# Hybrid attention encoder: two projections walked together behind each residual update, and gate projections moved into the last attention heads

**Trace summary.** The page is one execution under the profiler, slowest core; times in us unless marked ns, Lnnn a source line. Parts: engine busy times, 40 slices in busy tenths (PEclk is TensorE's granted clock), DMA queues, the critical chain, the costliest instruction groups (busy, mean ns, idle before and its releaser), DMA issues.

```text
span 2735.4 us, 46601 instructions
## 1 busy us (share of the span) xinstructions
PE 2524.6 (92%) x17836; PEld 2386.7 (87%) x17836; DVE 1464.2 (54%) x2248; ACT 799.4 (29%) x1432; POOL 827.2 (30%) x335
## 2 busy tenths in 40 slices
PE   8799999999989899999788999899999898999996
PEld 7679889988978799999787898798889787999995
DVE  5761564364564845245757515635645548354276
ACT  4442122244334311111224421223433342111112
POOL 3113223212423234344321132132224232444342
PEclk9999999999999899999999999999999899999997
DMA  4112112222212122222221121132232121222222
GB/s 143 41 48 81 53 49 87 67 87 82 85 60 91 53 80 85 85 84 85 70 78 42 55 81 47 49 93 76 74 97 78 58 90 54 85 86 85 85 86 81
DMA packets 65687, 204.73 MB, mean 75 GB/s; under 512 B 7936, under 2 KB 16000, under 8 KB 65360
## 3 DMA queue, kind: packets, MB, share of 16 engines
q10 hardware_dynamic: 47808, 174.08, 20.6%
q1 hardware_dynamic: 17680, 27.90, 3.1%
HBM read 190.93 MB, written 11.03 MB: 74 GB/s over the span
## 4 chain that ended last, share of the span: by engine, by line
PE 79%; DVE 10%; DVEq 6%; issue 3%; ACT 1%; DMA 0%; SPq 0%; ACTq 0%
PE job L356 67%; PE outp L404 4%; PE scores L384 3%; DVE rstd L1040 3%; DVEq L1067 2%; PE turn L394 1%; PE scores L277 1%; DVEq L1103 1%; DVE arena L1031 1%; PE job L365 1%; DVE rstd L1048 1%; DVEq L1205 1%; DVE x L1068 1%; DVEq L1046 1%; PE job L559 0%
## 5 line engine op out<-in xcount | busy, mean ns | idle before, releaser
L356 PE MATMUL job<-arena,w_hi 128*128 128x288 f32 (+1 forms) x9984 | 1796.5, 302 | 25.5 <-DVE small L1368 5.2
L356 PEld LDWEIGHTS job<-arena,w_hi 128*128 128x128 f32 x9984 | 1484.5, 191 | 67.3 <-issue 29.0
L659 POOL TENSOR_TENSOR w_lo<-raw,w_hi 128x1024 fp32r<-128x1024 f32 x331 | 827.0, 2499 | 1876.2 <-ACT w_hi L678 1876.2
L356 PE MATMUL job<-arena,w_lo 128*128 128x288 f32 (+1 forms) x4992 | 1080.7, 296 | 0.0
L356 PEld LDWEIGHTS job<-arena,w_lo 128*128 128x128 f32 x4992 | 813.2, 190 | 0.0
L678 ACT ACTIVATE w_hi<-raw 128x1024 fp32r<-128x1024 f32 x331 | 349.6, 1056 | 1076.1 <-PE job L356 896.4
L1014 DVE TENSOR_TENSOR tmp<-job,rstd 128x576 f32<-128x576 f32 x70 | 52.9, 756 | 288.9 <-PE job L356 288.4
L404 PEld LDWEIGHTS outp<-probT,v 128*128 128x128 f32 x992 | 129.0, 191 | 66.5 <-ACT probT L771 53.6
L404 PE MATMUL outp<-probT,v 128*128 128x128 f32 x992 | 150.9, 283 | 31.0 <-DVE arena L1111 22.0
L277 PE MATMUL scores<-q,const 128*128 128x288 f32 (+1 forms) x296 | 98.6, 469 | 69.4 <-ACT q L739 60.1
L1003 DVE CAST arena<-tmp 128x576 fp32r<-128x576 f32 x64 | 151.5, 2366 | 4.7
(11 more groups left out here) (150 smaller groups left out, 1754.2 us busy)
## 6 DMA issues: line engine op xcount, KB each, us to landing
raw<-in_w ACTq DMA_DIRECT2D x332, 512.0 KB, 3.6
bias<-in_bias SPq DMA_DIRECT2D x16, 256.0 KB, 2.7
x<-in_x SPq DMA_DIRECT2D x4, 576.0 KB, 8.9
cs<-in_rope SPq DMA_DIRECT2D x4, 576.0 KB, 4.7
out_o_bandk<-k SPq DMA_DIRECT2D x8, 288.0 KB, 2.9
out_o_bandv<-tmp SPq DMA_DIRECT2D x8, 288.0 KB, 3.1
out_y<-x SPq DMA_DIRECT2D x1, 2304.0 KB, 6.9
bias<-in_mem SPq DMA_DIRECT2D x8, 256.0 KB, 3.8
```

Of the source, the lines that this page charges most:

```text
L356: mm = pe.matmul(ps[0:m, po:po + nn], w[:, s, c:c + m], x[:, k, so:so + nn], start=(k == 0 and w is WHI and x is hl[0]), stop=(k == kt - 1 ...
L659: nc.gpsimd.tensor_tensor(WLO[:, u % RING, :], RAWS[:, u % RAW, :], WHI[:, u % RING, :].bitcast(F32), ALU.subtract).then_inc(lo_done, 1)
```

**Starting point.**

| | before |
|---|---|
| time, median of 3 runs | 2757.44 us (2749.91 to 2758.75) |
| the profiled execution's own time | 2737.19 us |
| its span | 2735.4 us |
| TensorE matmul busy | 2524.6 us (92%) |
| VectorE busy | 1464.2 us (54%) |
| ScalarE busy / GpSimd busy | 799.4 us (29%) / 827.2 us (30%) |
| mean granted TensorE clock | 0.968 |

**Task.**

```python
def rms_norm(x, g):
    y = xf * lax.rsqrt(jnp.mean(xf * xf, axis=-1, keepdims=True) + EPS)
    return (y * g)
def trunk_layer(x, ...):
    u = rms_norm(x, P['g_pre_mix'][l])
    zq, zkv, zpe, rq, rk, rv, rg, cq, ck, cv, zg = split_cols(einsum('bsd,de->bse', u, P['w_in'][l]))
    ...                                       # A latent attention (8 heads), B retention (4), C band attention (8)
    br_a, br_b, br_c = o_a @ w_br_a, y_b @ w_br_b, o_c @ w_br_c
    gates = jax.nn.sigmoid(zg + P['b_gate'][l])            # 3 x D_MODEL columns
    merged = gates[:, :, 0] * br_a + gates[:, :, 1] * br_b + gates[:, :, 2] * br_c
    x = x + rms_norm(merged @ w_out, P['g_post_mix'][l])
    u = rms_norm(x, P['g_pre_mem'][l])
    x = x + rms_norm(memory_attend(u, mem_k, mem_v, w_mem_q, w_mem_o), P['g_post_mem'][l])
    u = rms_norm(x, P['g_pre_ff'][l])
    h = jnp.square(jax.nn.relu(u @ P['w_up'][l]))
    x = x + rms_norm(h @ P['w_down'][l], P['g_post_ff'][l])
```

**Patch.**

1. At the pre-memory, pre-MLP and next-layer updates (and at the start) TensorE walks two projections together, `project_pair`, where it walked one; the sums of squares for the next layer are made within that pair and not at the end of the layer.
2. Memory attention: keys and values of head 1 as well as head 0 are projected before the queries, and the queries of heads 0 and 1 are the pair. The first head's items have no projections between them, only the turning of head 1's values.
3. Two of the eight gate projections of the latent branch go between the items of its last head, and two of the band branch between those of its last pair of heads (`gates_last`). In the retention branch four gates are made ahead instead of one; they are kept in `GATES_EARLY`.

```diff
+def gates_last(plan_at, feed_at, groups, per_group, stride, steps):
+    g0 = (groups - 1) * per_group
+    for i in range(2 * KT):
+        feed_at.setdefault((g0 + i * stride // 3, i * stride % 3), []).append(groups)
+    for step, off in enumerate(steps):
+        plan_at.setdefault(g0 + off, []).append((groups, step))
+gates_last(PLAN_MLA, FEED_MLA, MLA_HEADS, NQ, 1, (3, 4))
+gates_last(PLAN_BAND, FEED_BAND, BAND_HEADS // 2, 2 * NQ, 2, (5, 9))
 PLAN_MEM = plan(MEM_HEADS, NQ, (0, 1, 2, 0))
-MEM_FIRST = 3
-PLAN_MEM[-1] = PLAN_MEM[-1][MEM_FIRST:] + [(1, 0)]
-PLAN_MEM[0].remove((1, 0))
+PLAN_MEM[-1] = [(0, 3)]
+for _i, _step in ((0, 0), (0, 3), (1, 1)):
+    PLAN_MEM[_i].remove((1, _step))
+MEM_FIRST = [(0, 0), (0, 1), (1, 0), (0, 2), (1, 1)]
...
+        GATES_EARLY = TMP[:, 0], COS, SIN, Q[:, 0]
...
+                def project_pair():
+                    jobs = [(unit(), slot()) for _ in range(2)]
+                    for k in range(KT):
+                        stat(k, KT)
+                        wait_ready()
+                        for s, ps in jobs:
+                            for w, x in ((WHI, U_HL[0]), (WHI, U_HL[1]), (WLO, U_HL[0])):
+                                for po, nn, so in HALVES:
+                                    mm = pe.matmul(ps[:, po:po + nn], w[:, s, k * P:(k + 1) * P], x[:, k, so:so + nn],
+                                                   start=(k == 0 and w is WHI and x is U_HL[0]),
+                                                   stop=(k == KT - 1 and w is WLO))
+                            if k == KT - 1:
+                                mm.then_inc(job_done, 1)
...
+                def gates():
+                    for _ in range(2):
+                        yield from project_by_k(unit(), KT, U_HL)
+                        yield
...
-                project(unit(), KT, U_HL, each_ready=1)
-                for after in (None, None, latent_stats((0, QR), (1, QR)), latent_stats((2, QR)), None):
+                project_pair()
+                for after in (None, latent_stats((0, QR), (1, QR)), latent_stats((2, QR)), None):
                     project(unit(), KT, U_HL, amid=after)
...
-                branch(last_output_split)
+                branch(last_output_split, ahead=2)
...
-                        filler = j == 0 or p + 1 < RET_HEADS // 2
...
-                        if filler:
-                            project(unit(), KT, U_HL)
+                        project(unit(), KT, U_HL)
                         wait_ready()
                         plain(ONES, rstd2[:, :])
-                branch(wait_ready, ahead=1)
+                for _ in range(2):
+                    project(unit(), KT, U_HL)
+                branch(wait_ready, ahead=4)
...
-                branch(last_output_split, memory_stats)
+                branch(last_output_split, memory_stats, ahead=2)
...
-                stat_m()
...
-                        project(unit(), KT, U_HL, each_ready=int(h == 0), stats=(h == 0))
+                        if h == 0:
+                            project_pair()
+                        else:
+                            project(unit(), KT, U_HL)
...
+                    def keys():
+                        project(unit(), KT, MEM_HL, pieces=[(0, MEM, 0)], amid=None if h else stat_m)
...
                 def chunk(first=False):
-                    for e in range(KT):
-                        project(unit(), KT, U_HL, each_ready=int(first and e == 0), stats=(first and e == 0))
+                    if first:
+                        project_pair()
+                    for e in range(2 if first else 0, KT):
+                        project(unit(), KT, U_HL)
...
-                for k in range(KT):
-                    stat(k, KT)
...
                 # VectorE, residual update
                     invert(rstd[:, :])
+                    for step in between.get(-1, ()):
+                        step()
                     normed(0)
                     for k in range(KT):
...
+                        for step in between.get(k, ()):
+                            step()
...
                 # VectorE, end of retention
                 finish(RET_HEADS - 1)
+                is_ready(v.tensor_copy(small[:, 12:13], small[:, 13:14]))
                 store()
                 store()
-                is_ready(v.tensor_copy(small[:, 12:13], small[:, 13:14]))
-                dve.drain()
+                scale_job(GATES_EARLY[2])
                 wait_stores()
                 dve.sem_inc(phase_done, 1)
-                for b in range(2):
-                    v.memset(Q_EVEN[BAND_HD:P, b], 0.0)
-                    v.memset(Q_ODD[0:BAND_HD, b], 0.0)
-                branch(False, ahead=1)
+                scale_job(GATES_EARLY[3])
+                branch(False, clear_queries, ahead=4, early=GATES_EARLY)
...
-                for step in steps_mem(0)[:MEM_FIRST]:
-                    step()
-                update_x("post_mix", "pre_mem")
+                first = [steps_mem(h)[step] for h, step in MEM_FIRST]
+                first[0]()
+                update_x("post_mix", "pre_mem", {-1: first[1:3], 0: first[3:4], 1: first[4:]})
```

More of the change, by code:

```diff
@@ L279, in add_squares @@
                 mm.then_inc(sq_used, 1)
-            for k in range(KT):
-                pe.wait_ge(sq_ready, k + 1)
-                add_squares(k, KT)
             with pe.Fori(0, DEPTH) as l:
-                n = counts("job", "unit", "sq", "ready", "item")
+                n = counts("job", "unit", "ready", "item")
+                n["sq"] = 0
                 at = dict(job=0, unit=0)
@@ L413, in attend_fed @@
                     base = n["item"]
-                    per_group = len(flat) // (1 + max(g for gs in places.values() for g in gs))
+                    last = max(g for gs in places.values() for g in gs)
+                    per_group = len(flat) // last
                     for _ in pieces(0):
@@ L417, in attend_fed @@
                     values_job = n["job"]
-                    groups = {g: pieces(g) for gs in places.values() for g in gs}
+                    groups = {g: pieces(g) if g < last else gates() for gs in places.values() for g in gs}
                     def fill(j, gap):
@@ L481, in branch @@
                     for e2 in range(KT // 2):
-                        for e in range(ahead if e2 == 0 else 0, 2):
-                            project(unit(), KT, U_HL)
+                        for e in (2 * e2, 2 * e2 + 1):
+                            if e >= ahead:
+                                project(unit(), KT, U_HL)
                         if e2 == 0:
@@ L596, in memory_stats, with values_t, values @@
                         stat(k, KT, [(0, MEM, 0)])
-                branch(last_output_split, memory_stats)
+                branch(last_output_split, memory_stats, ahead=2)
                 for e in range(KT):
                     project(unit(), KT, U_HL, each_ready=2 * (e == 0))
-                stat_m()
                 def steps_mem(h):
                     def query():
-                        project(unit(), KT, U_HL, each_ready=int(h == 0), stats=(h == 0))
-                        pe.wait_ge(kv_loaded[h % 2], (l * 4 + 2 + h // 2 + 1) * 32)
-                    return [lambda: project(unit(), KT, MEM_HL, pieces=[(0, MEM, 0)])] * 2 + [
-                        lambda: turn_values([(0, P, 0), (P, P, 1)]), query]
+                        if h == 0:
+                            project_pair()
+                        else:
+                            project(unit(), KT, U_HL)
+                        for b in range(2) if h == 0 else (h % 2,):
+                            pe.wait_ge(kv_loaded[b], (l * 4 + 2 + h // 2 + 1) * 32)
+                    def keys():
+                        project(unit(), KT, MEM_HL, pieces=[(0, MEM, 0)], amid=None if h else stat_m)
+                    def values_t():
+                        project(unit(), KT, MEM_HL, pieces=[(0, MEM, 0)])
+                    def values():
+                        c = h % 2 * MEM
+                        turn_values([(c, P, 0), (c + P, P, 1)], but=int(h == 0))
+                    return [keys, values_t, values, query]
                 heads = [dict(q=Q[:, h % 2], k=h % 2, rows=P, tiles=MEM_TILES, vs=h % 2)
                          for h in range(MEM_HEADS)]
-                for step in steps_mem(0)[:MEM_FIRST]:
-                    step()
+                for h, step in MEM_FIRST:
+                    steps_mem(h)[step]()
                 attend(heads, steps_mem, PLAN_MEM)
@@ L647, in _ @@
                     unit()
-                for k in range(KT):
-                    stat(k, KT)
                 counted(**n)
+            for k in range(KT):
+                pe.wait_ge(sq_ready, DEPTH * SQUARES + k + 1)
+                add_squares(k, KT)
         @block.gpsimd
@@ L684, in _ @@
             hi(0, 0, 0)
+            hi(1, 0, 1)
             def root_of_sum(dst, features, w=NT):
@@ L702, in _ @@
             for u in range(RAW):
```

(126 more changed lines are left out.)

**Effect.**

| | before | after |
|---|---|---|
| median | 2758.55 us (2749.24 to 2761.3, 16 runs) | 2744.76 us (2728.11 to 2753.06, 16 runs) |
| the profiled execution's own time | 2737.19 us | 2746.28 us |
| its span | 2735.4 us | 2744.5 us |
| the two MLP stages in that execution | 388.5 + 387.2 us | 399.4 + 399.3 us |

A forecast was written before the change was run, and what follows sets the result against it. TensorE was taken to bound the kernel, so only filling its waits pays. Gates about 25 us a layer, 50 in all, pairs about zero, 47 taken after new waits: 2710 us, range 2692 to 2734.

The forecast's parts named there:

- a pair adds nothing at an update before the MLP but loses a little: Update before the MLP: two projections make TensorE the pace at 2.7 us, reciprocal about 3 us later; loss 3 us a layer.
- the start loses 4 us: Start of the kernel: walking two projections together there was expected to lose 4 us.
- the pairs sum to zero: Start, updates before MLP and memory, layer boundary: losses and gains of projections walked in pairs sum to about zero.
- The boundary: Layer boundary, where the squares had been summed alone: a gain of 4 us.
- The new order before the memory attention: Before memory: more work fits the gaps, but the first head's items lose their filling; net gain 3 us a layer.
- two gates between the last band items are nearly free, 11 us a layer: Last band heads: two gates, 12.8 us, nearly fit for free in the 29 us stretch; about 11 us saved.
- two gates in the last latent head save 6 us: Last latent head: some 13 us for five items, about 20 us with two gates; 6 us saved.
- three gates at the end of retention save 7.5 us a layer: End of retention: three gates fit in 21.2 us; branch starts about 5 us later with 12.8 us more done; 7.5 saved.
- new waits of the weight ring and of VectorE's evictions take some 3 us: Whole kernel: new waits of the weight ring and VectorE's evictions likely, so 47 of the 50 us saving was taken.

**Why the kernel became 13 us faster and not 47.**

Main cause: two sums of the forecast failed. The gate projections alone saved about 26 us and not 50 (2727.6 against 2758.3 us, ratio 0.9904), and walking two projections together at the updates, which was forecast to cost nothing on balance, took 13 to 17 us of that back (13 by the ratios, 14 by the two traces without their MLP stages, 17 by the medians). With a single projection before the MLP the kernel took 2726.2 us, with start and boundary as before 2733.8, against 2744.8 us for the whole change.

- **That a pair adds nothing at an update before the MLP but loses a little: right in mechanism, undersized.** The forecast was a loss of 3 us a layer; 4.8 were measured. The round per tile of x went from 2.31 to 2.57 us, 2.1 us in eight rounds. Part of the rest is the slow beginning: the first sum and pair after TensorE's 7.7 us wait took 5.2 us at the lower clock level, 2.9 of them for the pair, of which one projection would have had half to do. About 1 us is not assigned. Behind it TensorE waits 7.8 us and not 2.4, as both PSUM slots are full until the reciprocal. The granted clock of that stretch went from 0.84 to 0.80, with TensorE waiting 15.5 us in it and not 10.1. The Trainium skill (TensorE: Matmul & The Clock Gate, HAM oscillation — how this bites in real kernels) describes bursts of matmuls that start at half clock because TensorE waited before them. The trace agrees: behind the 7.7 us wait the first four matmuls of the sums took 2.29 us, in later rounds 0.97.
- **That the start loses 4 us: the mis-sized term of the pairs.** It lost 10. The forecast saw that the reciprocal would come later. It did not see that the first sum would come 3.2 us later, as ScalarE now rounds the second weights (8.74 us) before the first tile of x (9.70 us), nor that TensorE would then stand 5.4 us for the reciprocal, where before three and a half projections ran without a break behind the sums. Undoing both together gave 9.6 us back at the start; they were not undone one by one.
- **That the pairs sum to zero: this step failed.** Start and pre-MLP updates cost 10.0 and 9.5 us. The boundary gave 3.0 in the profile of the change (77.65 us), but another execution with the same boundary took 79.25, within the 79.0 to 80.6 of those without the pair (forecast: 4). The new order before the memory attention gave 4.3 us a layer (forecast: 3): from the output projection to that attention's last reciprocal five executions with the old order took 182.5 to 186.8 us a layer, three with the new one 179.6 to 182.3. These add up to a cost of some 8 to 10 us; the rest of the 13 to 17 is not assigned.
- **That two gates between the last band items are nearly free, 11 us a layer: wrong by a factor of four.** 2.5 us a layer were measured, and putting these gates back cost 4.9 us in their stage, both layers together. Two things were missed. The first is the price of the attention's own work, which the forecast took as 32 us less three projections, 12.8 us. That window holds 127 matmuls of projections and not 144, and only 98 of the attention, where the last stretch of 29 us, which it was set against, holds 133: at 6.4 us a projection the 98 took some 15 us (an estimate from these rows), so the 133 need about 20 and not 12.8. In the filled last group 130 of them and the two gates took 31.7 us (625.4 to 657.1), with TensorE 31.0 us busy in the window around it. From the retention branch's last matmuls to the band branch's first product it took 140.0 us with the two gates between the items and 134.0 with them behind, so they save 6.8 of their 12.8 us there. The second is the load of the memory rows, which had 12.8 us of gates to hide behind and was laid bare; with the memory rows handled one product later the branch took 72.7 and not 76.9 us, and the two gates and that delay together brought 6.6 us a layer against the gates behind the attention. The forecast priced the place the gates went to and not the place they left.
- **That two gates in the last latent head save 6 us: oversized, by the same price.** 1.2 and 2.8 us in this pair of profiles, 2.3 a layer on average over the six changed kernels' profiles and two of before. The forecast gave the head's own work 6.5 us by the band's price. The head alone took 14.0 us (180.96 to 194.95), in which TensorE was busy 11.8 us; with 12.8 us of gates it took 24.0, so its own work still needs 11.2, 2.4 of them waits.
- **That three gates at the end of retention save 7.5 us a layer: right in size.** From the second-last reciprocal of retention to the branch's end the two traces differ by 7.6 and 8.9 us (by about 5 in the whole stage, as the changed kernel's execution was some 3 us slower ahead of that point, in work that is the same; 6.9 for the whole stage on average over all profiles). Part of it is not filling: the wait for the stores and the clearing of the band's query tiles, 426.7 to 431.6 us in the chain of before, no longer stand ahead of the branch. From the second-last sum's start to the branch's unbroken run it took 22.1 us with 81 matmuls, 17.6 us busy at a clock of 0.69, and now takes 11.3 us with 57, busy throughout at 0.74; the 24 matmuls that moved are 3.2 us of the difference, 7.6 us are gained.
- **That new waits of the weight ring and of VectorE's evictions take some 3 us: the wrong wait.** The one that came was the memory load's.

What is open: some 5 us of the pairs' cost, and what the two causes at the start cost each. Stages whose code is the same differ by up to 5.5 us a layer between executions, with the place where the clock falls and the pace described below, so no single pair of profiles settles a difference of a few microseconds.

**What to carry to other kernels.**

Where a reciprocal or another late factor gates the eviction, work walked behind its input fills PSUM slots, not time: count the slots, and see what ran under the factor before. When work is moved to fill a gap, price the place it leaves as well: a load may have been hidden behind it. When a stretch is priced by subtracting a known part, count per operation what each window holds: equal lengths do not mean equal work. And compare profiles stage by stage, stages of unchanged code first; only then is a difference of spans a result.

**What the runs showed of the hardware that was not expected.**

The same matmuls, 128x288, back to back, at a granted clock of 1.00, run at one of two paces: the MLP's 2976 take 387 to 389 us (0.130 us each) or 397 to 399 us (0.134 us each). The pace is not the kernel's: the unchanged kernel had the quick one in both layers in one execution (388.5 and 387.2 us), and quick then slow in another (387.16 and 397.06 us). The kernel with a single projection before the MLP had slow then quick (397.08 and 387.16 us). Shorter stretches show it too: 624 matmuls took 81.28 us once and 83.3 to 83.5 us otherwise. Nothing in the rows beside it differs (the load on DMA is 0.25 to 0.29 in both), and what sets it was not found. It makes up to 23 us of a span, while the 16 runs of a kernel spread over 12 us before and 25 us after. So the profiled executions need not be typical: both of the kernel before (2737.2 and 2742.8 us) lie under the lowest of its 16 runs (2749.2). An estimate from these rows: the other stages of before (1959.8 or 1956.8 us) with two slow MLPs (397 to 399 us each) and the 1.8 us that a time exceeds its span give 2753 to 2760 us, where the median is 2758.6. A median of a few runs carries this too, which is one more reason to read the differences above from stages.
